# Attention: order of two VectorE jobs within a unit, copying turned probabilities first and masking logits second

### What is the reference?

```python
# 1024 prompt tokens (8 tiles of 128), 64 sample tokens (1 tile), 8 heads of 64
logits = einsum('bthd,btkhd->bthk', q, k_sel) * HEAD_DIM ** -0.5
logits = where(valid, logits, -inf)
probs  = softmax(logits)
out    = einsum('bthk,btkhd->bthd', probs, v_sel)
# followed by: output projection, memory cross-attention, squared-ReLU MLP
```

### What was edited?

In each step VectorE first copies the turned probabilities of unit g-2 out of PSUM (a job only for tiles 4 to 7), and then masks the logits of unit g; before, the mask came first. The instructions, their sizes and all semaphores are the same; only VectorE's order differs.

```diff
             for g in range(UNITS + 6):
+                if 0 <= g - 2 < UNITS:
+                    copies(g - 2)
                 if g < UNITS:
                     hd, p, hh, i = unit(g)
                     r, n = rows_of(i), len(halves(LIM[i]))
...
                     dve.tensor_tensor_reduce(out=..., in0=ps[...], in1=c.mask[...], ...).then_inc(masked, 1)
-                if 0 <= g - 2 < UNITS:
-                    copies(g - 2)
                 if g in GATES:
                     gate.gate(dve, GATES[g], gate.BANK[GATES[g]])
```

### What does the profiler show before the change?

The page is one execution under the profiler, slowest core; times in us unless marked ns, Lnnn a source line. Parts: engine busy times, 40 slices in busy tenths (PEclk is TensorE's granted clock), DMA queues, the critical chain, the costliest instruction groups (busy, mean ns, idle before and its releaser), DMA issues. The chain is left out here.

```text
span 1572.5 us, 23248 instructions
## 1 busy us (share of the span) xinstructions
PE 1474.1 (94%) x8555; PEld 1275.9 (81%) x8555; DVE 1044.0 (66%) x1468; ACT 726.9 (46%) x1517; POOL 731.6 (47%) x533
## 2 busy tenths in 40 slices
PE   5988999999899988999989999999998899999996
PEld 4966999988666667889867999999997678887785
DVE  6438899999556546541747897777786368455567
ACT  6347567883566754232634442222222244444353
POOL 4333112107766625211032588788775336444364
PEclk9999999999899999999999999999999999999998
DMA  6222311112201005313043233344445953333256
GB/s 220 63 75 67 95 41 41 52 50 71 65 27 44 19 28 187 100 48 121 15 161 121 78 129 124 122 146 148 149 135 196 344 167 108 92 97 94 67 155 200
DMA packets 124333, 167.54 MB, mean 107 GB/s; under 512 B 9408, under 2 KB 68544, under 8 KB 124224
## 3 DMA queue, kind: packets, MB, share of 16 engines
q1 hardware_dynamic: 124224, 166.08, 32.8%
HBM read 117.41 MB, written 48.64 MB: 106 GB/s over the span
## 5 line engine op out<-in xcount | busy, mean ns | idle before, releaser
L160 POOL TENSOR_TENSOR w_lo_ring<-w_raw_ring,w_hi_ring 128x1024 fp32r<-128x1024 f32 (+1 forms) x37 | 92.8, 2512 | 226.2 <-ACT w_hi_ring L154 225.7
L2842 PE MATMUL ps<-w_hi_ring 128*128 128x512 f32 x448 | 177.2, 396 | 15.2 <-POOL w_lo_ring L2479 14.7
L2842 PE MATMUL ps<-w_hi_ring,w_lo_ring 128*128 128x512 f32 x448 | 176.2, 393 | 0.0
L2842 PE MATMUL ps<-w_lo_ring,w_hi_ring 128*128 128x512 f32 x448 | 176.2, 393 | 0.0
L2703 DVE TENSOR_TENSOR w_lo_ring<-w_raw_ring,w_hi_ring 128x512 fp32r<-128x512 f32 x112 | 90.3, 813 | 79.7 <-ACT w_hi_ring L2567 78.9
L2479 POOL TENSOR_TENSOR w_lo_ring<-f_w,w_hi_ring 128x512 fp32r<-128x512 f32 x64 | 91.8, 1439 | 108.7 <-ACT w_hi_ring L2573 108.5
L2567 ACT ACTIVATE w_hi_ring<-w_raw_ring 128x512 fp32r<-128x512 f32 x112 | 70.5, 629 | 125.3 <-PE ps L2842 106.7
L1091 DVE TENSOR_SCALAR_CACHE_REDUCE p_junk<-mask,p_cand 128x512 uint8<-128x512 f32 (+3 forms) x132 | 117.0, 942 | 12.3 <-DVE p_bits L1115 12.0
L191 PE MATMUL ps<-hth,w_hi_ring 128*128 128x384 f32 (+4 forms) x472 | 115.8, 333 | 4.9 <-PEq L1896 2.4
L2842 PEld LDWEIGHTS ps<-w_hi_ring 128*128 128x128 f32 x448 | 85.4, 191 | 36.8 <-issue 18.1
L191 PE MATMUL ps<-hth,w_lo_ring 128*128 128x384 f32 (+4 forms) x472 | 114.8, 331 | 0.0
(11 more groups left out here) (349 smaller groups left out, 4141.2 us busy)
## 6 DMA issues: line engine op xcount, KB each, us to landing
w_raw_ring<-hd SPq DMA_DIRECT2D x112, 256.0 KB, 2.7
w_raw_ring<-in_w SPq DMA_DIRECT2D x32, 512.0 KB, 4.6
hd<-f_mixed SPq DMA_DIRECT2D x64, 256.0 KB, 3.9
f_w<-in_w SPq DMA_DIRECT2D x16, 1024.0 KB, 8.3
w_raw_ring<-in_w_in SPq DMA_DIRECT2D x24, 512.0 KB, 3.8
hd<-f_hq SPq DMA_DIRECT2D x48, 256.0 KB, 4.8
n_xin<-in_x_prompt SPq DMA_DIRECT2D x8, 512.0 KB, 5.7
w_raw_ring<-in_w_o SPq DMA_DIRECT2D x8, 512.0 KB, 3.7
```

Source lines behind the costliest of these rows:

```text
L160: pool.tensor_tensor(self.lo[:, slot, 0:width], self.raw[:, g % 2, 0:width], self.hi[:, slot, 0:width].bitcast(F32), ALU.subtract).then_in ...
L2842: last = pe.matmul(ps[:, 4 * (i % 2) + t, :], a, b, start=(i not in (2, 6) and j == 0 and x == 0), stop=(j == NJ - 1 and x == 2), skip_gro ...
```

### How long did it take before?

| what | us |
|---|---|
| time, median of 3 (lowest to highest) | 1574.55 (1572.58 to 1575.33) |
| the profiled execution: its time / its span | 1574.27 / 1572.5 |
| busy in the span: PE / PEld / DVE / ACT / POOL | 1474.1 / 1275.9 / 1044.0 / 726.9 / 731.6 |
| masking (L1420), first to last start | 425.7 to 572.1 |
| masking (L1420), 72 of them, median duration | 0.692 |
| stretch 443 to 563 (120 us): PE / DVE / ACT busy | 111.98 / 69.72 / 82.22 |

### Faster or slower?

New time over old: 1.0041, so close to no change.

The changed kernel takes 1581.23 us (median; 1577.38 to 1585.44), the kernel before, run beside it, 1575.30 us (1572.50 to 1576.73). The ratio is 1.0041, with a 95% interval of 1.0029 to 1.0053: slower by 4.6 to 8.3 us; the medians differ by 5.93 us. The prediction was 1581.5 us, slower.

The account below looks back on a forecast made before the run. TensorE, busy 112 of 120 us, was taken to set the attention stage's pace. About 0.95 us for each of 8 heads, 7.6 us, less a little for later slack, added 7 us: 1581.5 us, range 1575.5 to 1588.0.

Parts of the forecast that it names:

- strongest way to the other side: Attention stage: exponential's delay hidden because TensorE has enough to do before the turning; 9.2 us won, about 1566 us; faster: chance 0.08.
- the first place: Step masking tile 6 (896 columns), copying for tile 7: 0.55 us wait goes, logits 0.1 us late, turning 0.6 us later.
- beside masks with slack: The other two copies of a head, besides those at the 896- and 768-column units: they fall beside masks with slack.
- the wait of 0.55 us: TensorE's idle before the next turning, since the copy starts only after the 896-column mask: claimed gone with the copy first.
- the second place: Step masking tile 5 (768 columns), copying for tile 6: the same happens once more in each head, estimated another 0.35 us.

### Why was the prediction right?

**Main cause.** The change makes the masks of the two long tiles of a head, 6 and 5 (896 and 768 keys), late, because VectorE, with the copy first, must wait until TensorE has turned (transposed) part of an older tile. In one head the mask of tile 6 began 1.10 us later than before, counted from that tile's first logits. TensorE meets the late mask in two ways: its logits two tiles on need the bank that the mask reads, and its turning of the masked tile needs the exponential, which comes behind the mask. The attention stage, from its first logits to the next stage's first matmul, grew from 158.30 to 164.58 us, by 6.28 us, and the kernel by 0.41% (0.29 to 0.53%). With the exponentials of these two tiles cut to 128 columns the same change lengthened the stage by 0.75 us only (158.28 to 159.03 us); the cut alone, in the old order, changed nothing (158.28 against 158.30 us). So about 5.5 of the 6.3 us come by way of the exponential. The cut also frees ScalarE sooner for its own copies, but TensorE's recorded wait for those was 0.9 us before, after the change and with the cut alike, so none of the 5.5 us is seen to come that way.

**The removed wait was real, and was spent at once.** TensorE had waited 9.2 us for VectorE's copies; after the change no such wait is left. TensorE instead waited 6.0 us for exponentials, 5.8 us of it ahead of turning tiles 6 and 5, and 4.4 us for masks. These idle times understate the loss: TensorE's records in the stage show 1.0 us more idle time and 5.3 us more busy time for the same matmuls, because successive matmuls overlap less around a wait. The prediction's strongest way to the other side was that the exponential's delay is hidden and the 9.2 us are won, for about 1566 us (1574.55 less 9.2 is 1565.35). The delay wasn't hidden; and even with the exponentials cut, when TensorE's waits for them fell to 0.6 us, the stage was no shorter than before, 159.03 against 158.30 us, since the logits that wait for the mask had taken the gain, as the prediction said of the first place.

**Which masks matter.** The copy comes in four steps of a head. Moving it ahead of the mask at the sample tile and tile 0 alone left the stage at 158.27 us, as the prediction had it ("beside masks with slack"). Behind these two steps the program places the products with V, so TensorE asks for the exponentials later; that this is the reason was read from the order of the program and not tried by itself. At tile 6 alone it cost 3.51 us, at tile 5 alone 2.31 us, 5.82 us together.

**The first place, at tile 6, was read rightly, step by step.** Forecast: the wait of 0.55 us goes, the next logits start 0.1 us late, the turning of tile 6 about 0.6 us late. Measured in one head: the turning that had waited starts 0.51 us earlier, the logits 0.13 us late, and the turning of tile 6 0.51 us late.

**The division between the two places was a little off.** The prediction took 0.6 us at the first and an estimated 0.35 us more at the second, tile 5. In the same head, the removal of the wait for the copy at tile 5 brought TensorE back from +0.51 to +0.06 us; then the late exponential of tile 5 set it back to +1.14 us, of which 1.01 us were left at the next head. So the second place, its removed wait set off, added 0.50 us. With the copy first at one place alone such a head lost 0.50 us (tile 6) or 0.43 us (tile 5). The first place was sized too high and the second too low. That the sum for this head, 0.95 us, comes so near to 1.01 us is partly luck, as the 0.35 us rested on no row.

**The sum was too high by the heads that lose less.** Forecast 0.95 us in each of 8 heads, 7.6 us, cut to 7 us for slack; measured 6.28 us in the stage and 5.93 us between the medians. Every second head loses 1.0 us. The heads between lose 0.76 us, as the wait for the copy at tile 5 that is won there had been 0.93 us instead of 0.54 us. The first head loses none: from its first logits to those of the second head took 16.90 us before and 16.88 us after. There TensorE stood idle for 0.92 us with the old order and 0.33 us with the new before the second head's logits at 441.86 and 444.84 us. GpSimd, whose part of the next keys and queries these logits need, ended it at 441.77 and 444.74 us; so, by the times, the loss fell into a wait for GpSimd that was there anyway. That the forecast of 1581.5 us lies only 0.27 us from the measured 1581.23 us is luck: the forecast added 7 us to 1574.55 us, while the kernel before took 1575.30 us beside the changed one.

**VectorE's idle time.** Its idle time ahead of the copies rose from 2.8 to 42.8 us, and most of it cost nothing: much of it had stood ahead of the masks (58.2 us before, 24.9 us after), and with the copy first at the sample tile and tile 0 alone it was 15.7 us with the stage as long as before. What cost was what stood behind the copy: logits that could have been masked while the copy wasn't possible yet. In one head of the changed kernel VectorE stood idle for 3.28 us before the copy; the last matmul of the 896 columns of logits had ended at 495.18 us by its record, the copy came only at 495.73 us, and the mask began at 496.33 us, behind the copy. The Trainium skill (Perfetto Trace Analysis, Tensor Engine Instruction) says that the queues of VectorE and ScalarE are strict FIFO. The trace agrees: the mask whose input was there stayed behind the copy.

### What carries over to other kernels?

In an engine's queue, put first the job whose input is there first, and look at who needs its result: the mask's input came before the copy's, and its result fed a longer chain (mask, exponential, turning). A wait that the bottleneck engine shows for one job is only worth what is left after the job put behind it has become late; follow that job's consumers to the next time that the bottleneck engine asks for them. The same swap is free or costly from step to step, so try it step by step: here two of four steps were free and two cost 2.3 and 3.5 us.

### What did the runs show that was not expected?

The stage starts at other times in traces of kernels that run the same instructions ahead of it: the first logits lay at 424.96, 427.96, 429.68, 430.76, 427.45, 427.06 and 428.65 us in the seven profiled executions, a spread of 5.8 us, about as much as the change itself. Within the stage, a pair of heads repeats far better: 37.74 us before, 37.74 us with the swap in the two free steps, 37.75 us with short exponentials in the old order; the stage itself took 158.30, 158.27 and 158.28 us in these three. An effect of 0.15% was told from none there (the copy first at tile 5 alone, +2.31 us), where the time of the kernel could not tell it.
